# Mixture-of-experts encoder: the sample tokens' matmuls in seven blocks per expert instead of ten

### What is the reference?

```python
D_MODEL, D_FF, N_EXPERTS, CAPACITY_FACTOR = 1024, 2816, 16, 2

def expert_choice_moe(h, w_router, w_gate, w_up, w_down):
    ...
    cap = CAPACITY_FACTOR * t // N_EXPERTS     # 128 for the prompt, 32 for the sample
    gates, idx = lax.top_k(aff.T, cap)
    xe = jnp.take(xt, idx, axis=0)
    a = jnp.einsum("ecd,edf->ecf", xe, w_gate)
    b = jnp.einsum("ecd,edf->ecf", xe, w_up)
    ye = jnp.einsum("ecf,efd->ecd", jax.nn.silu(a) * b, w_down)
    ye = ye * gates[..., None].astype(ye.dtype)
    out = jnp.zeros_like(xt).at[idx.reshape(-1)].add(ye.reshape(-1, d))
```

### What does the change do?

The sample's blocks become larger. Gate and up go in groups of three chunks (0 to 2, 3 to 5, 6 to 8, and the two left over), so that there are four blocks; down goes in four, four and three units. A block of three chunks has 64 matmuls of 256 columns for the first two chunks, as before, and then 64 of 128 columns for the third, in columns of the same bank that were free. Its third chunk has a product of its own (`svs2`, `pvs2`) and a transpose of its own. Transposes of two neighbouring chunks of the prompt go to neighbouring columns of one bank, so that one copy and one subtraction serve both. The slots of `raw` are freed by the new block ends.

```diff
-BATCHES = (NC + 1) // 2
-ENDS = [min(4 * b + 3, 2 * NC - 1) for b in range(BATCHES)] + [2 * NC + 2, 2 * NC + 5, 2 * NC + 8, UNITS - 1]
+TRIOS = [tuple(range(c, min(c + 3, NC))) for c in range(0, NC, 3)]
+BATCHES = len(TRIOS)
+ENDS = [2 * trio[-1] + 1 for trio in TRIOS] + [2 * NC + 3, 2 * NC + 7, UNITS - 1]
+TURNS = 2 * BATCHES
...
+        def turned(c, w):
+            b, o = ((7, 0), (7, FW), (3, 0))[c % 3]
+            return bank(b)[:, o:o + w * P].rearrange("p (b n) -> p b n", b=w)
...
-                if b < BATCHES - 1:
-                    act.activation(svs[:, :], bank(2)[:, P:2 * P], ACT.Silu).then_inc(sS_ok, 1)
-                else:
-                    act.activation(svs[0:64, :], bank(2)[64:P, 0:P], ACT.Silu).then_inc(sS_ok, 1)
-
-            def product_hi(e, c):
-                act.wait_ge(pT_ok, e * NC + (c + 1))
-                gb = g[:, 2 * c * GB:(2 * c + 2) * GB].rearrange("p (b n) -> p b n", b=2)
...
+                if len(TRIOS[b]) == 3:
+                    act.activation(svs2[0:64, :], bank(2)[64:P, 2 * P:3 * P], ACT.Silu).then_inc(sS2_ok, 1)
+                act.activation(svs[:, :], bank(2)[:, P:2 * P], ACT.Silu).then_inc(sS_ok, 1)
+
+            def product_hi(e, n, c, w):
+                act.wait_ge(pT_ok, e * TURNS + (n + 1))
+                gb = g[:, 2 * c * GB:(2 * c + w) * GB].rearrange("p (b n) -> p b n", b=w)
+                act.activation(gb[:, :, P:2 * P], turned(c, w), ACT.Copy).then_inc(gh_ok, 1)
...
             def transposed_s(e, b):
                 pe.wait_ge(pS_ok, e * BATCHES + (b + 1))
...
+                if len(TRIOS[b]) == 3:
+                    pe.wait_ge(pS2_ok, e * (BATCHES - 1) + (b + 2))
+                    pe.transpose(bank(3)[:, FW + P:FW + 2 * P], pvs2[:, :], ident[:, :])
                 pe.transpose(bank(3)[:, FW:FW + P], pvs[:, :], ident[:, :]).then_inc(sT_ok, 1)
...
+                first = 2 * TRIOS[b][0]
                 for k in range(KD):
                     for q in range(QS):
-                        if b < BATCHES - 1:
-                            unit = 4 * b + 2 * (q // 2) + k // KH
-                            w = raw[:, unit % RAW, (k % KH) * 2 * FW:(k % KH + 1) * 2 * FW]
-                            w = w.rearrange("p (m h f) -> p h m f", m=2, h=2)[:, q % 2, :, :]
-                            o = bank(2)[q * CAPS:(q + 1) * CAPS, 0:2 * P]
-                        else:
-                            unit = 4 * b + k // KH
+                        unit = first + 2 * (q // 2) + k // KH
+                        w = raw[:, unit % RAW, (k % KH) * 2 * FW:(k % KH + 1) * 2 * FW]
+                        w = w.rearrange("p (m h f) -> p h m f", m=2, h=2)[:, q % 2, :, :]
+                        last = pe.matmul(bank(2)[q * CAPS:(q + 1) * CAPS, 0:2 * P], xTs[:, k, :], w,
+                                         start=k == 0, stop=k == KD - 1, skip_group_check=True)
+                if len(TRIOS[b]) == 3:
+                    for k in range(KD):
+                        for q in range(QS):
+                            unit = first + 4 + k // KH
                             w = raw[:, unit % RAW, (k % KH) * 2 * FW + q * P:(k % KH) * 2 * FW + (q + 1) * P]
-                            o = bank(2)[q * CAPS:(q + 1) * CAPS, 0:P]
-                        last = pe.matmul(o, xTs[:, k, :], w, start=k == 0, stop=k == KD - 1, skip_group_check=True)
+                            last = pe.matmul(bank(2)[q * CAPS:(q + 1) * CAPS, 2 * P:3 * P], xTs[:, k, :], w,
+                                             start=k == 0, stop=k == KD - 1, skip_group_check=True)
                 last.then_inc(pe_s, 1)
...
                         if b > 0:
                             transposed_s(e, b - 1)
-                            transposed(e, 2 * b - 1)
+                            transposed(e, 3 * b - 1, 2 * b - 1, True)
                         if b < BATCHES - 1:
-                            transposed(e, 2 * b)
+                            transposed(e, 3 * b, 2 * b, False)
+                            transposed(e, 3 * b + 1, 2 * b, True)
+                        else:
+                            transposed(e, 3 * b, 2 * b, True)
                         sample_in(e, b)
```

More of the change, by code:

```diff
@@ L149, in build @@
         yS = at("yS", 98 * KB, [P, DQ])
[L150 to L153, removed]
+        pv = at("pv", 110 * KB, [P, 4, FW])
+        sv = at("sv", 114 * KB, [P, FW])
+        svs = at("svs", 115 * KB, [P, P])
+        pvs = at("pvs", 115 * KB + 512, [P, P])
+        svs2 = at("svs2", 205 * KB, [P, P])
+        pvs2 = at("pvs2", 205 * KB + 512, [P, P])
         fx = at("fx", 117 * KB, [P, TILES, D])
@@ L268, in build @@
         pS_ok = sem("pS_ok")
+        sS2_ok = sem("sS2_ok")
+        pS2_ok = sem("pS2_ok")
         sT_ok = sem("sT_ok")
@@ L384, in _ @@
             sp.wait_ge(sl_ok, E * UNITS)
-            sp.wait_ge(gl_ok, E * NC)
+            sp.wait_ge(gl_ok, E * TURNS)
             sp.wait_ge(pe_unit, E * UNITS)
@@ L647, in silu_s @@
                     act.wait_ge(pS_ok, e * BATCHES + b)
-                if b < BATCHES - 1:
-                    act.activation(svs[:, :], bank(2)[:, P:2 * P], ACT.Silu).then_inc(sS_ok, 1)
-                else:
-                    act.activation(svs[0:64, :], bank(2)[64:P, 0:P], ACT.Silu).then_inc(sS_ok, 1)
-            def product_hi(e, c):
-                act.wait_ge(pT_ok, e * NC + (c + 1))
-                gb = g[:, 2 * c * GB:(2 * c + 2) * GB].rearrange("p (b n) -> p b n", b=2)
-                act.activation(gb[:, :, P:2 * P], bank((7, 3)[c % 2])[:, 0:FW].rearrange("p (b n) -> p b n", b=2),
-                               ACT.Copy).then_inc(gh_ok, 1)
+                if len(TRIOS[b]) == 3:
[5 more added lines that the diff above has]
+                act.activation(gb[:, :, P:2 * P], turned(c, w), ACT.Copy).then_inc(gh_ok, 1)
             def product_s(e, b):
@@ L661, in product_s @@
                 if b < BATCHES - 1:
-                    act.wait_ge(pT_ok, e * NC + (2 * b + 2))
-                w = 4 if b < BATCHES - 1 else 2
-                act.activation(gs[:, 4 * b:4 * b + w, :], bank(3)[:, FW:FW + w * CAPS].rearrange("p (b n) -> p b n", b=w),
+                    act.wait_ge(pT_ok, e * TURNS + (2 * b + 2))
+                w = 2 * len(TRIOS[b])
+                act.activation(gs[:, 6 * b:6 * b + w, :], bank(3)[:, FW:FW + w * CAPS].rearrange("p (b n) -> p b n", b=w),
                                ACT.Copy).then_inc(gs_ok, 1)
@@ L683, in expert @@
                             product_s(e, b - 1)
-                            product_hi(e, 2 * b - 1)
-                        if b < BATCHES - 1:
-                            product_hi(e, 2 * b)
+                            product_hi(e, 2 * b - 1, 3 * b - 1, 2)
+                        product_hi(e, 2 * b, 3 * b, 4 if b < BATCHES - 1 else 2)
                         silu_s(e, b)
@@ L689, in expert @@
                         product_s(e, BATCHES - 1)
-                        product_hi(e, NC - 1)
+                        product_hi(e, TURNS - 1, NC - 1, 2)
                         if not last:
@@ L939, in product, with product_lo @@
                 dve.wait_ge(s_ok, e * NC + (c + 1))
[L940 to L946, removed]
+                dve.tensor_tensor(pv[:, c % 4, :], sv[:, :], bank(c % 2)[:, 0:FW], ALU.mult).then_inc(p_ok, 1)
+            def product_lo(e, n, c, w):
+                dve.wait_ge(gh_ok, e * TURNS + (n + 1))
+                gb = g[:, 2 * c * GB:(2 * c + w) * GB].rearrange("p (b n) -> p b n", b=w)
+                dve.tensor_tensor(gb[:, :, 0:P], turned(c, w), gb.bitcast(F32)[:, :, P:2 * P], ALU.subtract).then_inc(gl_ok, 1)
             def product_s(e, b):
                 dve.wait_ge(sS_ok, e * BATCHES + (b + 1))
-                n = P if b < BATCHES - 1 else 64
-                dve.tensor_tensor(pvs[0:n, :], svs[0:n, :], bank(2)[0:n, 0:P], ALU.mult).then_inc(pS_ok, 1)
+                if len(TRIOS[b]) == 3:
+                    dve.wait_ge(sS2_ok, e * (BATCHES - 1) + (b + 1))
+                    dve.tensor_tensor(pvs2[0:64, :], svs2[0:64, :], bank(2)[0:64, 2 * P:3 * P], ALU.mult).then_inc(pS2_ok, 1)
+                dve.tensor_tensor(pvs[:, :], svs[:, :], bank(2)[:, 0:P], ALU.mult).then_inc(pS_ok, 1)
             def expert(e, last):
@@ L964, in expert @@
                         if b > 0:
-                            product_lo(e, 2 * b - 1)
-                        if b < BATCHES - 1:
-                            product_lo(e, 2 * b)
+                            product_lo(e, 2 * b - 1, 3 * b - 1, 2)
+                        product_lo(e, 2 * b, 3 * b, 4 if b < BATCHES - 1 else 2)
                         product_s(e, b)
                     if i == ENDS[BATCHES]:
-                        product_lo(e, NC - 1)
+                        product_lo(e, TURNS - 1, NC - 1, 2)
                         if not last:
@@ L976, in _ @@
                 dve.wait_ge(acc_out[s], 16 * (TILES // 2 + 1))
+            dve.memset(pvs2[:, :], 0.0).then_inc(pS2_ok, 1)
```

(23 more changed lines are left out.)

### What does the profiler show before the change?

The page is one execution under the profiler, slowest core; times in us unless marked ns, Lnnn a source line. Parts: engine busy times, 40 slices in busy tenths (PEclk is TensorE's granted clock), DMA queues, the critical chain, the costliest instruction groups (busy, mean ns, idle before and its releaser), DMA issues.

```text
span 2645.9 us, 46472 instructions
## 1 busy us (share of the span) xinstructions
PE 2466.8 (93%) x18269; PEld 1904.4 (72%) x18269; DVE 1653.1 (62%) x1448; ACT 1355.8 (51%) x1466; POOL 269.8 (10%) x191
## 2 busy tenths in 40 slices
PE   5999879519999999999999999999999999999994
PEld 4888768417777777777777777777777777777772
DVE  4334443577666766666666666676767666766663
ACT  5222322116555655565655556565556555655553
POOL 0010110010102020202020202020111102020000
PEclk8999889759999999999999999999999999999997
DMA  3110323607888888889897989798888888888875
GB/s 116 40 40 17 110 99 114 229 22 255 282 270 296 289 289 294 271 286 287 286 291 275 285 292 286 280 285 291 285 288 289 285 273 294 290 288 296 255 286 178
DMA packets 460730, 627.25 MB, mean 237 GB/s; under 512 B 21392, under 2 KB 400528, under 8 KB 460304
## 3 DMA queue, kind: packets, MB, share of 16 engines
q1 hardware_dynamic: 452176, 598.88, 67.1%
q0 software_dynamic: 8384, 25.71, 3.8%
HBM read 598.31 MB, written 26.21 MB: 236 GB/s over the span
## 4 chain that ended last, share of the span: by engine, by line
PE 91%; DVE 5%; DMA 1%; ACT 1%; issue 1%; SPq 0%; POOL 0%; POOLq 0%; ACTq 0%; DVEq 0%
PE ps L292 21%; PE ps L293 20%; PE ps L294 20%; PE ps L1191 12%; PE ps L1013 9%; PE ps L1203 6%; PE ps L1165 1%; DVE idx L902 1%; DVE A L904 1%; DVE vals L900 1%; PE ps L1124 1%; PE ps L1152 1%; DMA wo_raw<-in_w_out_dram 1%; DVE fo L991 0%; DVE wof_l L804 0%
## 5 line engine op out<-in xcount | busy, mean ns | idle before, releaser
L930 DVE TENSOR_TENSOR spl_l<-raw,spl_h 128x2048 fp32r<-128x2048 f32 x528 | 1210.1, 2292 | 651.3 <-ACT spl_h L630 645.7
L630 ACT ACTIVATE spl_h<-raw 128x2048 fp32r<-128x2048 f32 x528 | 1010.6, 1914 | 556.8 <-PE ps L294 556.8
L292 PE MATMUL ps<-spl_h,xT 128*128 128x512 f32 x1408 | 559.3, 397 | 5.6 <-DVE spl_l L930 5.6
L294 PE MATMUL ps<-spl_h,xT 128*128 128x512 f32 x1408 | 549.7, 390 | 0.0
L293 PE MATMUL ps<-spl_l,xT 128*128 128x512 f32 x1408 | 549.2, 390 | 0.0
L292 PEld LDWEIGHTS ps<-spl_h,xT 128*128 128x128 f32 x1408 | 264.5, 188 | 97.3 <-issue 38.7
L1191 PE MATMUL ps<-raw,xTs 128*32 128x256 f32 (+1 forms) x6144 | 324.1, 363 | 0.0
L294 PEld LDWEIGHTS ps<-spl_h,xT 128*128 128x128 f32 x1408 | 264.6, 188 | 55.9
L293 PEld LDWEIGHTS ps<-spl_l,xT 128*128 128x128 f32 x1408 | 264.8, 188 | 52.4
L292 PE MATMUL ps<-spl_h,g 128*128 128x512 f32 x704 | 281.8, 400 | 0.0
L293 PE MATMUL ps<-spl_l,g 128*128 128x512 f32 x704 | 275.3, 391 | 0.0
(11 more groups left out here) (188 smaller groups left out, 2157.1 us busy)
## 6 DMA issues: line engine op xcount, KB each, us to landing
raw<-in_w_up_dram SPq DMA_DIRECT2D x352, 512.0 KB, 6.1
raw<-in_w_gate_dram SPq DMA_DIRECT2D x352, 512.0 KB, 7.2
raw<-in_w_down_dram SPq DMA_DIRECT2D x176, 1024.0 KB, 8.6
win_raw<-in_w_in_dram SPq DMA_DIRECT2D x16, 512.0 KB, 3.9
xt<-in_x_dram SPq DMA_DIRECT2D x10, 512.0 KB, 8.6
xr<-in_x_dram SPq DMA_DIRECT2D x10, 512.0 KB, 4.0
acc_dram<-xr SPq DMA_DIRECT2D x10, 512.0 KB, 2.6
xn_dram<-xn SPq DMA_DIRECT2D x10, 512.0 KB, 2.9
```

The costliest lines, as they stand in the source:

```text
L292: eng.matmul(o, a_h, b_h, start=first, stop=False, skip_group_check=True)
L294: return eng.matmul(o, a_l, b_h, start=False, stop=last, skip_group_check=True)
L630: act.activation(spl_h[:, i % SPL, :], raw[:, i % RAW, :], ACT.Copy).then_inc(sh_ok, 1)
L930: dve.tensor_tensor(spl_l[:, i % SPL, :], raw[:, i % RAW, :], spl_h[:, i % SPL, :].bitcast(F32), ALU.subtract).then_inc(sl_ok, 1)
```

### How fast was the old version?

| what | value |
|---|---|
| measured, median of 3 (range) | 2646.32 us (2646.3 to 2647.97) |
| the profiled execution: its own time; its span | 2647.69 us; 2645.9 us |
| busy share of the span: PE, PEld, DVE, ACT | 93%, 72%, 62%, 51% |
| PE busy from 1500 to 2000 us | 500.00 us, granted clock 1.00 |
| DMA share and rate in that stretch | 0.86, 285 GB/s |
| mean of a prompt matmul 128x512 (L293, L294) | 390 ns |
| sample matmuls of gate and up (L1191) | 6144, 363 ns mean |
| sample matmuls of down (L1203) | 2816, 381 ns mean |

### What did the forecast say?

TensorE, always busy in the experts' stage, was taken as the limit; net about 1.1 us an expert, times 16 = 17.6 us, cut to 16 us for pauses, gave 2630 us, between 2624 and 2642 eight times in ten.

### Did it help?

About level: a run takes 0.47% less time than it did.

The changed kernel took 2633.99 us in the median of five runs (2633.74 to 2636.84), against 2646.73 us for the kernel before in runs beside it (2646.3 to 2647.97): 12.7 us less, a ratio of 0.9953 with a 95% interval of 0.994 to 0.9966. The profiled execution took 2633.78 us in all, with a span of 2631.9 us (2645.9 before).

What follows compares the result with a forecast made beforehand.

Steps and rivals of the forecast that it cites:

- That TensorE alone counts: Experts' stage: TensorE is busy for the whole of each 500 us window, so only what leaves its stream counts.
- The prices of the blocks: TensorE, per expert: two gate-and-up blocks (0.8 us) and one down block (0.5) go, 0.13 and 0.07 us come; net about 1.1.
- What takes some back: TensorE in the experts' stage: pauses inside the longer blocks may take some of 17.6 us back, leaving 16 us.
- The rival: the weight stream: Weights late at both six-unit releases per expert, 2.2 us against 1.1 gained, about 2664 us; slower by over 0.2%: 0.08.
- the fourth unit: Weight load behind a six-slot release: lands 16.4 us after it, split could start at 16.3, about one microsecond to spare.

### Why the direction was right, and where the sum missed

The change took 12.7 us off 2646.7 us. The main cause is that TensorE, which is the limit of the experts' stage, changes three times less per expert between the prompt's fp32r matmuls and the sample's small f32 matmuls. One change to and fro costs about 0.44 us: with nothing altered but the down blocks, three instead of four, the kernel before took 2640.18 instead of about 2647.8 us, and each expert 125.74 instead of 126.18 us.

**That TensorE alone counts.** Right. The prediction took TensorE as always busy in that stage, so that only its own stream matters. After the change it lacks 2.7 us in 1500 us of being always busy, all of it at the boundaries between experts, where its loop goes back.

**The prices of the blocks.** Right in sum for gate and up: the prediction put down 0.8 us for two switches, less 0.13 us for one transpose more and 0.07 us for two passes of 128 columns in place of one of 256, that is 0.60 us; the stage went from 83.81 to 83.22 us, 0.59 us. A little high for down: 0.5 us was put down, and 0.44 to 0.45 us came (the down stage went from 42.37 to 41.92 or 41.93 us where nothing stops). Only the down part was also measured by itself; that the gain of gate and up is the price of switching rests on this sum and on TensorE being always busy. Together 1.04 us an expert instead of 1.1, times 16 = 16.6 us instead of 17.6.

**What takes some back.** This step failed in kind and in size. The prediction allowed 1.6 us for pauses inside the longer blocks. There are none inside them. What takes time back is the way back of TensorE's loop over the experts, of which the prediction did not speak, so that its term for it was nothing. The change made the last block before it 48 sample matmuls instead of 32, and there TensorE then stood 0.31 us, 13 times: 4.1 us. The sum that fits is 16.6 - 4.1 = 12.5 us, against 12.7 us measured. The forecast of 16 us less was near because the allowance, made for another reason, stood in part for this loss.

That it is the way back, and no wait for data, was shown in three ways. In the changed kernel's own trace the stop is missing at the loop's entry and exit, behind the same 48 matmuls. It follows the length of the last block: with 32 sample matmuls before the way back it is zero in both kernels, with 48 it is 0.31 us in the changed kernel and 0.94 us in the kernel before (which then took 2659.75 us, 11.9 us longer), with 64 it is 2.06 us (2669.75 us). And with TensorE's loop written out, behind 64 matmuls, it was gone and the kernel took 2628.64 us. A longer loop body, the other candidate, does not do it: the body of the kernel before is the shorter one and stands longer.

```profile
L1254 PEldq COMPARE_BRANCH  x13: 340/352/382, 839.6 to 2353.9; - x13
L1271 PEldq COMPARE_BRANCH  x13: 333/349/447, 839.0 to 2340.7; - x13
L1271 PEldq COMPARE_BRANCH  x13: 1156/1245/1408, 837.0 to 2342.5; - x13
L1254 PEldq COMPARE_BRANCH  x13: 1767/1847/2152, 839.4 to 2364.7; - x13
L1271 PEldq COMPARE_BRANCH  x13: 2705/2993/3265, 837.5 to 2374.0; - x13
```

At the loop's exit, where it is not taken, the branch lasts 0.08 to 0.09 us in each of them. In each the taken branch starts about 1.29 us before the next prompt matmul could follow, with 20 sample matmuls still to start, and where TensorE stands, that matmul starts 0.36 us after the branch ends. So some 0.93 us of branch are hidden, by the same work in every version, and the stop is what goes beyond: means of 1.25, 1.87 and 2.99 us leave 0.32, 0.94 and 2.06 us. A long last block does not hide less; the branch itself gets longer behind it.

What it waits for stands among the DMA transfers: 16 KB in a queue that the profile calls instruction. Between 1588.40 and 1588.60 us of the changed kernel's profile, for instance, there is one:

```profile
q8 instruction: 1, 0.02, 35.1%
```

It starts at 1588.48 us and takes 1.12 us; the branch runs from 1589.82 to 1591.06 us, and the matmul follows at 1591.42. In all 39 stops (13 in each of three runs) the branch ends 2.48 to 2.65 us after the start of such a transfer, whether that start lies 1.35 us ahead of the branch in the mean (changed kernel), 0.68 us ahead (kernel before with 48 last) or 0.45 us behind the branch's start (64 last). Where nothing stops, the transfer starts 2.9 to 6.0 us ahead, and the branch takes 0.33 to 0.45 us. So by its times the branch waits for code, and the same 48 matmuls give two different stops because the fetch comes at two different times. What sets the time of the fetch is not shown.

The Trainium skill describes in Advanced Engine Details and Errata, section Sequencer Loop, that engine instructions are pushed into a queue, while a control instruction is executed by the sequencer's own program. The trace agrees: where TensorE stands, 20 queued matmuls start while the branch still runs. The Trainium skill's page Runtime: NRT & Kernel Launch, section Instruction fetch mechanics, says that a taken branch to a target outside the loaded pages forces a fetch before execution goes on. The trace agrees in so far as each branch that stops TensorE ends at a fixed distance behind a fetch, within 0.17 us; which code that fetch brings, the trace does not name.

**The rival: the weight stream.** The prediction's way to a slower kernel was that the slots, freed six at a time with five units ahead, would let the weights come late, by 2.2 us an expert, for 2664 us. It did not happen. The loads do take longer from issue to landing, as the page of each kernel shows; first before, then after (line names left out by the page, KB each, median us):

```profile
raw<-in_w_up_dram SPq DMA_DIRECT2D x352, 512.0 KB, 6.1
raw<-in_w_gate_dram SPq DMA_DIRECT2D x352, 512.0 KB, 7.2
raw<-in_w_down_dram SPq DMA_DIRECT2D x176, 1024.0 KB, 8.6
```

```profile
raw<-in_w_up_dram SPq DMA_DIRECT2D x352, 512.0 KB, 8.5
raw<-in_w_gate_dram SPq DMA_DIRECT2D x352, 512.0 KB, 8.7
raw<-in_w_down_dram SPq DMA_DIRECT2D x176, 1024.0 KB, 10.4
```

But behind a release the DMA brought 312 GB/s, not the 291 that the estimate took, so that a unit of 1.05 MB needs 3.4 us instead of 3.6, and TensorE was busy for 16.30 of 16.30 us there. The prediction's two times for the fourth unit, landing 16.4 us after the release and split at 16.3, leave no spare, though it wrote one microsecond. In the trace, behind the release at 1511.06 us, this unit landed at 1526.82 and its split by ScalarE began at 1528.08: the spare of about a microsecond was there.

### What carries over to other kernels?

Where one engine is always busy, count the changes between kinds of its work and price one from start-to-start distances; here 0.40 to 0.44 us for each of three, less the 0.20 us that the new blocks add, times 16. Before regrouping the work of a loop body, look at what stands last before the way back: if it becomes a longer row of short instructions, the branch may have to wait for its code in the open, as here, and it is enough to put the long block elsewhere (five, four and two units instead of four, four and three: no stop) or to write the loop out. Compare the boundary inside a loop with its entry and exit, which have the same work and no way back.

### What did the runs show of the hardware, unexpected?

- The taken branch of TensorE's loop took 0.33 to 0.45 us behind a last block of 32 sample matmuls, 1.16 to 2.15 us behind 48 and 2.71 to 3.27 us behind 64. In all 39 stops it ended 2.48 to 2.65 us after a 16 KB instruction transfer had begun; some 0.93 us of it stayed hidden behind queued matmuls.
- After a stop of about 2 us TensorE's granted clock fell to the 1.2 GHz level for some 3 us, behind every second expert: matmuls 0.43 us apart instead of 0.23. It cost 1.62 us each time, and left with the stop. The length of the stop does not tell which ones it follows: the longest, 2.32 us, had none behind it.
- A releaser in the trace can be a bystander: the longest stops were put down to VectorE's `spl_l`, and went when TensorE's loop alone was changed.
